# Sample states updated in four row groups, and the first mixing unit inside the scan's last step

**Profile.** The page is one execution under the profiler, slowest core; times in us unless marked ns, Lnnn a source line. Parts: engine busy times, 40 slices in busy tenths (PEclk is TensorE's granted clock), DMA queues, the critical chain, the costliest instruction groups (busy, mean ns, idle before and its releaser), DMA issues.

```text
span 1996.4 us, 39920 instructions
## 1 busy us (share of the span) xinstructions
PE 1960.8 (98%) x13684; PEld 1911.9 (96%) x13684; DVE 928.1 (46%) x1840; ACT 965.4 (48%) x1714; POOL 1244.4 (62%) x564
## 2 busy tenths in 40 slices
PE   8999999999999999999999999999999999999998
PEld 8999999999899999999999999899999999999997
DVE  4222047888646426221052210678885462364422
ACT  4334357777533444343354333677774334444432
POOL 5666764555566666667766677545555666666675
PEclk9999999999999999999999999999999999999999
DMA  4444433555544443444434444335555444434453
GB/s 172 147 137 153 158 117 110 175 168 173 163 153 148 140 147 111 142 137 157 154 113 144 147 154 158 103 113 175 173 176 164 142 142 147 154 110 147 147 166 113
DMA packets 87707, 292.08 MB, mean 146 GB/s; under 512 B 16336, under 2 KB 17488, under 8 KB 87632
## 3 DMA queue, kind: packets, MB, share of 16 engines
q1 hardware_dynamic: 68544, 249.13, 37.4%
q10 hardware_dynamic: 19088, 41.97, 6.0%
HBM read 269.11 MB, written 21.95 MB: 146 GB/s over the span
## 4 chain that ended last, share of the span: by engine, by line
PE 87%; DVE 5%; ACT 3%; issue 1%; DVEq 1%; DMA 1%; POOL 1%; ACTq 0%; SPq 0%; POOLq 0%
PE gb L1198 23%; PE gb L1202 23%; PE gb L1201 23%; PE gb L1214 2%; PE gb L1217 2%; PE gb L1221 2%; PE kb L1423 2%; DVE alo L833 2%; ACT ahi L516 1%; PE kb L1387 1%; PE kb L1380 1%; DVE x L855 1%; PE kb L1412 1%; POOL wlo L397 1%; PE kb L1405 1%
## 5 line engine op out<-in xcount | busy, mean ns | idle before, releaser
L397 POOL TENSOR_TENSOR wlo<-wraw,whi 128x1024 fp32r<-128x1024 f32 x474 | 1140.5, 2406 | 662.3 <-ACT whi L483 626.2
L1198 PE MATMUL gb<-ahi,whi 128*128 128x336 f32 (+1 forms) x1920 | 615.1, 320 | 5.1 <-ACT bc L583 3.7
L1202 PE MATMUL gb<-ahi,wlo 128*128 128x336 f32 (+1 forms) x1920 | 609.2, 317 | 0.0
L1201 PE MATMUL gb<-alo,whi 128*128 128x336 f32 (+1 forms) x1920 | 608.6, 317 | 0.0
L483 ACT ACTIVATE whi<-wraw 128x1024 fp32r<-128x1024 f32 x469 | 490.0, 1053 | 203.9 <-PE gb L1198 146.2
L1198 PE MATMUL gb<-bhi,whi 128*128 128x336 f32 (+1 forms) x1240 | 391.1, 315 | 1.1 <-DVE blo L1149 0.7
L1201 PE MATMUL gb<-blo,whi 128*128 128x336 f32 (+1 forms) x1240 | 388.9, 314 | 0.0
L1202 PE MATMUL gb<-bhi,wlo 128*128 128x336 f32 (+1 forms) x1240 | 388.9, 314 | 0.0
L1198 PEld LDWEIGHTS gb<-ahi,whi 128*128 128x128 f32 x1920 | 364.3, 190 | 9.3 <-ACT bc L583 5.3
L1201 PEld LDWEIGHTS gb<-alo,whi 128*128 128x128 f32 x1920 | 364.6, 190 | 0.0
L1202 PEld LDWEIGHTS gb<-ahi,wlo 128*128 128x128 f32 x1920 | 363.1, 189 | 0.0
(11 more groups left out here) (210 smaller groups left out, 2358.2 us busy)
## 6 DMA issues: line engine op xcount, KB each, us to landing
wraw<-wts SPq DMA_DIRECT2D x474, 512.0 KB, 3.2
ssm_o<-tail ACTq DMA_DIRECT2D x32, 576.0 KB, 4.1
st<-ssm_in ACTq DMA_DIRECT2D x32, 512.0 KB, 3.3
x<-x_in ACTq DMA_DIRECT2D x2, 672.0 KB, 5.2
pool_o<-tail ACTq DMA_DIRECT2D x2, 540.0 KB, 4.6
y<-fo ACTq DMA_DIRECT2D x4, 256.0 KB, 2.2
tail<-pst_in ACTq DMA_DIRECT2D x2, 480.0 KB, 6.2
cst<-cst_in SPq DMA_DIRECT2D x2, 288.0 KB, 3.7
```

Of the source, the lines that this page charges most:

```text
L397: pool.tensor_tensor(wlo[:, s, :], wraw[:, s, :], whi[:, s, :].bitcast(F32), ALU.subtract).then_inc(w_lo, 1)
L1198: ins = pe.matmul(gb[bank][:, 0:n], whi[:, slot, w], xh, start=first and j == 0, stop=False)
L1201: pe.matmul(gb[bank][:, 0:n], whi[:, slot, w], xl, start=False, stop=False)
L1202: ins = pe.matmul(gb[bank][:, 0:n], wlo[:, slot, w], xh, start=False, stop=last and j == tiles - 1)
```

**Old kernel.**

- time, median of 3 runs: 1997.44 us (1995.58 to 1997.53)
- the profiled execution's own time: 1998.15 us
- its span: 1996.4 us
- busy share of the span: TensorE / VectorE / ScalarE / GpSimd: 98% / 46% / 48% / 62%
- step of the scan, from one update to the next (chain of waits): 12.53 us
- granted TensorE clock from 335 to 520 us (scan of the first layer): 1.00
- granted TensorE clock from 520 to 545 us (its last step, start of mixing): 0.86
- busy VectorE / ScalarE from 335 to 520 us, of 185 us: 153.8 us / 142.5 us

**Computes.**

```python
def ssd_scan(xh, dt, a_neg, bm, cm, init, front, chunk):
    ...
    xdt = xc * dtc[..., None]
    ...
    y_intra = jnp.einsum('bcigr,bcjgrp->bcigrp', cb[..., None] * lmat, xdt)
    decay_end = jnp.exp(acum[:, :, -1:] - acum)
    cs = jnp.einsum('bcjgn,bcjgrp->bcgrpn', bc, xdt * decay_end[..., None])
    chunk_decay = jnp.exp(acum[:, :, -1])
    def step(s, inp):
        cs_c, d_c = inp
        return s * d_c[..., None, None] + cs_c, s
    ...

def mixer(h, ssm0, conv0, pool0, pos0, front, chunk, prm, l):
    ...
    y, new_ssm = ssd_scan(xs, dt, a_neg, bm, cm, ssm0.astype(f32), front, chunk)
    y = y + prm['d_skip'][l].astype(f32)[:, None] * xs
    y = rmsnorm(y * jax.nn.silu(z), prm['ssd_norm'][l])
    ssd_out = y @ prm['w_ssd_branch'][l]
    pooled, new_pool = multiscale_pool(u, pool0, pos0, prm['pool_w'][l], prm['pool_scale'][l])
    pool_out = pooled @ prm['w_pool_branch'][l]
    merged = jax.nn.sigmoid(g_ssd) * ssd_out + jax.nn.sigmoid(g_pool) * pool_out
    return merged @ prm['w_out'][l], new_ssm, new_conv, new_pool
```

**Patch.** x is kept with its sample tokens twice (400 columns instead of 336), so that a fourth transpose puts the sample tokens on all 128 partitions. The update is again 8 matmuls of 32 rows, now in four row groups, with two sequences for each group and one PSUM bank for each group; the state add on VectorE reads four banks with 256 columns each. x times decay has a fourth chunk, and B kept apart has two sequences for each row instead of eight. In a layer's last step the u unit of the mixing stage stands between the sample product and the chunk-state product, ScalarE copies the sample product out before the gate, and it splits the mixing stage's next two weight units behind the gate, before the rest of the step.

```diff
@@ -222,6 +222,7 @@
         ysb = sb("ysb", [P, P])
         st = sb("st", [P, SEQS * P])
         eab = sb("eab", [P, 2, T])
+        twice = sb("twice", [P, 2, SAMPLE + T])
 
         class Carve:
 
@@ -246,7 +247,10 @@
         c = Carve(flat(fo))
         cb = c.take(N_GROUPS, T)
         pst = c.take(2, P)
-        bm = c.take(SEQS, P, rows=SAMPLE)
+        bm = c.take(2, P)
+        xdec = c.take(4, P)
+        dtd = c.take(4, N_HEADS)
+        own_half = c.take(SEQS // 2, rows=SAMPLE)
 
         c = Carve(flat(sq))
         sp = c.take(6, DK)
@@ -262,7 +266,6 @@
         c = Carve(tail[0][:, :])
         bt = c.take(N_GROUPS, 3, P)
         bcur = c.take(3, P)
-        dtd = c.take(3, N_HEADS)
         c = Carve(tail[0][:, :])
         ph = c.take(KD, SEQS * PHIST)
         up = [c.take(PW) for _ in range(2)]
@@ -270,7 +273,6 @@
         c = Carve(tail[1][:, :])
         so = c.take(SO)
         xdt = c.take(3, P)
-        xdec = c.take(3, P)
         dt = c.take(3, N_HEADS)
         pso = Carve(tail[1][:, :]).take(KD, PKEEP)
         win = [flat(sq)[:, i * PW:(i + 1) * PW] for i in range(2)]
@@ -361,6 +363,14 @@
 
             return (fo, x) if without_meta(L, stat) else (x, fo)
 
+        def update_bank(r, left):
+
+            if r < 2:
+                return kb[2 + r]
+            if left == 0:
+                return (kb[0], gb[Z_BANK])[r - 2]
+            return gb[XS_BANK] if left == 1 and r == 3 else gb[r]
+
         def tri(c):
             return (C_TRI0 if c == 0 else C_TRI1)
 
@@ -577,10 +587,14 @@
                 act.activation(kept[:, SEQS * HIST:CKEEP], xp[:, CW - HIST:CW], ACT.Copy).then_inc(cso_done, 1)
                 bias = par[:, L, bass.ds(G_CB + c, 1)]
                 act.wait_ge(cv_in, L * NXBC + c + 1)
-                act.activation(seqs(dst[:, 0:SAMPLE], STEPS), seqs(cv[:, 0:CP], CSTRIDE)[:, :, 0:STEPS], ACT.Silu, bias=bias)
+                sample = seqs(cv[:, 0:CP], CSTRIDE)[:, :, 0:STEPS]
+                if copies == 1:
+                    act.activation(seqs(dst[:, 0:SAMPLE], STEPS), sample, ACT.Silu, bias=bias)
+                else:
+                    act.activation(dst[:, 0:copies * SAMPLE].rearrange("p (r b s) -> p r b s", r=copies, s=STEPS), rep(sample, copies, 1), ACT.Silu, bias=bias)
                 if more:
                     history(L, c + 1)
-                act.activation(dst[:, SAMPLE:T], cv[:, CP:CW - HIST], ACT.Silu, bias=bias).then_inc(xbc_done, 1)
+                act.activation(dst[:, copies * SAMPLE:(copies - 1) * SAMPLE + T], cv[:, CP:CW - HIST], ACT.Silu, bias=bias).then_inc(xbc_done, 1)
 
             def head_weights(L, t):
 
@@ -627,18 +641,18 @@
                     ahead(L, "ssd", 1 + 2 * q, 2 * t - 2 * q)
                     first_chunk_state(L, t)
                     exp_l(L, t + 1, 1 - q)
-                    silu_xbc(L, 2 * N_GROUPS + t + 1, xs[:, 1 - q, :], XS_BANK, rows)
+                    silu_xbc(L, 2 * N_GROUPS + t + 1, xs[:, 1 - q, :], XS_BANK, rows, 2)
                 z = z_at(t, last)
                 if last:
                     first_chunk_state(L, t)
-                else:
-                    evict_ys(L, t)
+                evict_ys(L, t)
                 ahead(L, "ssd", z_at(q, last), 2 * t - 2 * q)
                 act.wait_ge(g_out, L * N_G + M0["ssd"] + z + 1 + RING)
                 zb = gb[z_bank(last)][:, 0:T]
                 act.activation(zb, zb, ACT.Silu).then_inc(gate_done, 1)
                 if last:
-                    evict_ys(L, t)
+                    ahead(L, "mix", 0)
+                    ahead(L, "mix", 1)
                 else:
                     act.wait_ge(st_dec, L * KI + t + 1)
                     load_states(L, t + 1)
@@ -729,8 +743,9 @@
 
 
                 def gate(m, first):
-                    ahead(L, "mix", 0, 4 * m)
-                    ahead(L, "mix", 1, 4 * m)
+                    if not first:
+                        ahead(L, "mix", 0, 4 * m)
+                        ahead(L, "mix", 1, 4 * m)
                     if first:
                         root(L, ST_Y)
                     ahead(L, "mix", 2, 4 * m)
@@ -918,8 +933,13 @@
 
             def group_b_apart(g):
 
-                dve.tensor_tensor(bm[:, :, :], rep(bt[0:SAMPLE, g, 0, :], SEQS, 1), rep(con[0:SAMPLE, C_BLK:C_BLK + SEQS], P, 2),
-                                  ALU.mult).then_inc(bm_ready, 1)
+                half = SAMPLE // 2
+                dve.tensor_tensor(bm[0:SAMPLE, :, :], rep(bt[0:SAMPLE, g, 0, :], 2, 1), rep(own_half[:, 0:2], P, 2), ALU.mult)
+                for r in range(2):
+                    rows = slice(r * half, (r + 1) * half)
+                    ins = dve.tensor_tensor(bm[SAMPLE + r * half:SAMPLE + (r + 1) * half, :, :], rep(bt[rows, g, 0, :], 2, 1),
+                                            rep(own_half[rows, 2:4], P, 2), ALU.mult)
+                ins.then_inc(bm_ready, 1)
 
             def heads(ap, at=2):
 
@@ -937,11 +957,12 @@
 
                 dve.wait_ge(xt_full, L * KI + t + 1)
                 xt = kb[0][:, 0:3 * P].rearrange("p (c h d) -> p c h d", c=3, h=2)
+                xt4 = kb[0][:, 0:4 * P].rearrange("p (c h d) -> p c h d", c=4, h=2)
                 v = [b[:, :, :].rearrange("p c (h d) -> p c h d", h=2) for b in (xdt, xdec)]
                 dve.tensor_tensor(v[0], xt, heads(dt[:, :, bass.ds(2 * t, 2)]), ALU.mult)
-                dve.tensor_tensor(v[1], xt, heads(dtd[:, :, bass.ds(2 * t, 2)]), ALU.mult).then_inc(xd_done, 1)
-
-            def ssd_step(L, t, j, g, g_next, last):
+                dve.tensor_tensor(v[1], xt4, heads(dtd[:, :, bass.ds(2 * t, 2)]), ALU.mult).then_inc(xd_done, 1)
+
+            def ssd_step(L, t, j, g, g_next, last, left=None):
                 kt, q = L * KI + t, j % 2
                 if not last:
                     conv(L, 2 * N_GROUPS + t + 1, M0["ssd"] + 2 * t + 1, XS_BANK)
@@ -982,9 +1003,10 @@
 
                 dve.wait_ge(st_dec, kt + 1)
                 dve.wait_ge(su_full, kt + 1)
-                for b in range(2):
-                    cols = slice(b * 4 * P, (b + 1) * 4 * P)
-                    ins = dve.tensor_tensor(so[:, cols], so[:, cols], kb[2 + b][:, :], ALU.add)
+                for r in range(4):
+                    b0 = r % 2 * SEQS // 2 + r // 2 * 2
+                    cols = slice(b0 * P, (b0 + 2) * P)
+                    ins = dve.tensor_tensor(so[:, cols], so[:, cols], update_bank(r, left)[:, 0:2 * P], ALU.add)
                 ins.then_inc(so_done, 1)
                 dve.wait_ge(hi_done, L * N_HI + H_Y + t + 1)
                 dve.wait_ge(sq_done, L * N_SQ + S_Y + t + 1)
@@ -1074,11 +1096,18 @@
                 conv(L, 2 * N_GROUPS, M0["ssd"], XS_BANK)
                 dve.memset(bcur[:, 0, :], 0.0)
                 clear_acc()
+                dve.tensor_tensor(own_half[:, :], con[0:SAMPLE, C_BLK:C_BLK + SEQS // 2], con[0:SAMPLE, C_BLK + SEQS // 2:C_BLK + SEQS], ALU.add)
                 dve.wait_ge(bt_free, (L + 1) * N_GROUPS)
                 group_b(0)
+                dve.drain()
                 group_b_apart(0)
                 dve.wait_ge(dec_done, L + 1)
-                dve.tensor_tensor(dtd[:, :, :], dt[:, :, :], dec[:, 0:DK].rearrange("p (c h) -> p c h", c=3), ALU.mult)
+                dve.tensor_tensor(dtd[:, 0:3, :], dt[:, :, :], dec[:, 0:DK].rearrange("p (c h) -> p c h", c=3), ALU.mult)
+                dve.drain()
+                dve.tensor_copy(dtd[0:SAMPLE, 3, :], dtd[0:SAMPLE, 0, :])
+                for r in range(2):
+                    half = SAMPLE // 2
+                    dve.tensor_copy(dtd[SAMPLE + r * half:SAMPLE + (r + 1) * half, 3, :], dtd[r * half:(r + 1) * half, 0, :])
                 dve.drain()
                 times_dt(L, 0)
                 times_l(L, 0, 0)
@@ -1355,10 +1384,15 @@
             def x_token_major(L, t, q):
                 pe.wait_ge(xbc_done, L * NXBC + 2 * N_GROUPS + t + 2)
                 for c, (c0, n) in enumerate(CHUNKS):
-                    ins = pe.transpose(kb[0][:, c * P:(c + 1) * P], xs[:, q, c0:c0 + P], cc(C_ID))
-                ins.then_inc(xt_full, 1)
-
-            def ssd_step(L, t, q, g, first, last):
+                    pe.transpose(kb[0][:, c * P:(c + 1) * P], xs[:, q, SAMPLE + c0:SAMPLE + c0 + P], cc(C_ID))
+                pe.transpose(kb[0][:, 3 * P:4 * P], xs[:, q, 0:P], cc(C_ID)).then_inc(xt_full, 1)
+
+            def mix_unit(L, k, n):
+
+                room(L, M0["mix"] + 3 * k + n, 3)
+                unit(L, U0["mix"] + 4 * k + n, slot_of("mix", n), (U_BANK, GATE_BANK)[n], ahi, alo, 0, True, True)
+
+            def ssd_step(L, t, q, g, first, last, left=None):
                 kt = L * KI + t
                 n0 = CHUNKS[0][1]
 
@@ -1405,6 +1439,8 @@
                         ins = pe.matmul(kb[2][32 * a:32 * a + 2 * STEPS, 0:P], cm[:, a, r, :], st[:, b * P:(b + 1) * P],
                                         start=r == 0, stop=r == 1)
                 ins.then_inc(ys_full, 1)
+                if last:
```

(31 more changed lines are left out.)

**Forecast.** In the scan TensorE works without a gap, but a VectorE and ScalarE ring with 0.27 us to spare was taken to keep the step from shrinking. Sum: 1997.4 + 1.5 + 0.5 + 0.6 = 2000 us; range 1988 to 2005 us.

**Outcome.** About level: a run takes 0.24% more time than it did.

The changed kernel takes 2001.62 us (median of 20 runs, 1994.87 to 2005.48) against 1997.36 us before (20 runs, 1992.84 to 1998.77): a ratio of 1.0024, 95% interval 1.0016 to 1.0032, slower by 4.3 us. The profiled execution took 2005.06 us, so it shows more of the loss than the median (span 2003.3 us against 1996.4 us).

A forecast was written before the change was run, and what follows sets the result against it.

The forecast's parts named there:

- the ring: Scan step, VectorE and ScalarE beside TensorE: only gap 0.27 us, chain 0.31 us longer, so 0.05 us more a step.
- the group borders: Scan steps where the next group of heads begins: up to 1 us lost over the kernel.
- the u unit: Each layer's last step: fills TensorE's wait, but TensorE then idles some 4 us before the spread; even to 1 us lost.
- TensorE's own work: Scan step: update about 0.6 us instead of 1.16 us, fourth transpose costs 0.18 us; about 0.35 us less a step.
- The step does not follow: Scan: step time was not expected to shrink with TensorE's work; 0.05 us more a step.
- The sum: Whole kernel: 1997.4 + 1.5 + 0.5 + 0.6 = 2000 us, no change.
- the steps away from the borders: Scan steps inside a group of heads: 0.05 us more each, 1.5 us lost over the kernel.
- The likeliest case: Whole kernel: time within 0.2% of the kernel before, chance 0.42.

**Why the prediction was right in time and right on the ring, and wrong on the group borders.**

The change made the kernel 4.3 us slower (1997.36 to 2001.62 us, ratio 1.0024, interval 1.0016 to 1.0032). The main cause is in the part that spreads the update over four row groups: alone it takes 2000.76 us, ratio 1.0021. Most of it lies at the last group border of each layer: VectorE now needs three operations instead of one to set the next group's B apart (B with zeros where a token is not of the sequence), they meet a weight subtraction on GpSimd there, one of them takes 2.6 us instead of 0.42 us, and the two steps behind it (12 and 13 of 0 to 15) are 5.9 us longer over the two layers in the profiled execution. Some 1.5 us of that came in the second layer alone, with a lower granted clock behind the wait. With the same operations put about 1.2 us earlier, none takes over 0.42 us, those steps are 5.6 us shorter, the other borders 2.2 us longer, and the kernel is 3.0 us faster than the changed one. That would be small beside the gain that the change aims at, but both gains were held back: the steps by VectorE and ScalarE; and that of the u unit, the mixing stage's first weight unit now inside each layer's last step, by a wait in the mixing stage.

- *TensorE's own work shrinks by about 0.35 us a step.* It shrank by 0.27 us: with half of VectorE's state add left out a step takes 12.26 us, against 12.53 us before. From the update's start to that of the transposes it is 0.66 us instead of 1.10 us; the other 0.17 us are put down to the fourth transpose, by subtraction.
- *The step does not follow, because a ring of VectorE and ScalarE (from the y product over the state add, the weight split and the conv tile back to the next y product) has only 0.27 us to spare and gets 0.31 us longer.* This was right. In the changed kernel TensorE's weight load waits 0.23 to 0.33 us in a step for ScalarE's copy of the state products, and the step takes 12.49 us in the mean; with half of the state add left out the wait is gone and it falls to 12.26 us. The size was off by 0.1 us a step: 0.05 us more was forecast, 0.04 us less was measured. VectorE's operations came as priced: scaled x (x times decay) starts 0.60 us before its successor instead of 0.47 us, the state adds take 1.32 us instead of 1.19 us. So the ring had about 0.1 us more slack than its one listed gap; where, no run took apart.
- *Up to 1 us at the group borders.* This step failed. The borders and the steps behind them cost 8.4 us in the profiled execution (3.1 and 5.3 us in the two layers). The prediction priced the ring there, and the four earlier borders came to about 2.5 us, whose cause was not taken apart. It left out that B apart had been changed from one operation to three, and steps 12 and 13 cost the other 5.9 us. It was taken as equal work; that one of the three would start behind a GpSimd instruction was readable in the trace before, where GpSimd's subtraction at that place took 2.67 us instead of 2.39 us, behind VectorE's one operation of 1.22 us.
- *In the last step the u unit fills TensorE's wait, but the pool history (an input that VectorE's first mixing operation waits for) comes later, the spread (the product that brings the inverse root to all partitions) then stands behind VectorE at about 543 us with TensorE idle for some 4 us, and the lower clock follows: even, or 1 us lost a layer.* The mechanism was right: TensorE waited 4.65 and 3.02 us before the spread, and the granted clock was 0.83 from 540 to 560 us. The spread came at 545.47 us, since the pool history was copied 8.9 us after its load was issued (5.3 us before); the DMA engines were busy all that time, at 289 GB/s, so the load probably shared it with more weight loads. Alone this part is 0.9991 (0.9982 to 1.0000), 1.8 us faster, a little better than even; on top of the row groups it adds 0.6 us (1.0024 against 1.0021), and the intervals don't tell these apart. With the reciprocal that the spread needs put ahead of VectorE's wait for the pool history the changed kernel takes 1993.3 us, so 8.4 us were held back there.
- *The sum, 2000 us and no change.* The time fell within 1.6 us of it, but by terms that were off in both directions: the steps away from the borders came out 2.6 us lower than forecast (1.1 us gained instead of 1.5 us lost), the u unit's part by itself about 2 us lower, and the borders 8 us higher in the profiled execution (8.4 us instead of 0.5 us). That the sum came so close is in part luck. The likeliest case, within 0.2%, was missed by 0.04%.

With both losses taken away, the three operations put earlier and the reciprocal ahead of the pool history, the same change takes 1987.33 us (0.9954). Even then the scans are 3.7 us longer than before, so the four row groups pay nothing over the scans: TensorE was not what held the step once it was a little faster.

The Trainium skill, "SBUF — State Buffer", section "Who interferes with whom", states that a VectorE instruction with two SBUF inputs contends with a GpSimd instruction that reads SBUF, that the port pair which they share is an exclusive lock, and that the order of issue decides which of them is blocked. The traces agree in both orders: 2.61 us instead of 0.42 us for VectorE's second 32-row operation when GpSimd was first, 2.67 us instead of 2.39 us for GpSimd's subtraction when VectorE was first.

**What to carry to other kernels.**

When an engine is busy all the time, look for the ring beside it and its smallest gap before counting what a shorter operation gives: here 0.27 us of work left TensorE and 0.04 us left the step. When one operation of VectorE on SBUF is cut into several, check what GpSimd does at that time, since each new start can fall behind a whole GpSimd instruction. When work is moved ahead of a chain, follow that chain to the next place where the engine needs it; if only program order ties two things together (the reciprocal and the pool history), untie them in the same change.

**What the runs showed that was not expected.**

- Short waits can cost more than their length, and not each time. Behind the last border of the first layer step 13 took 13.00 us at a granted clock of 1.00 (494 to 508 us) in the changed kernel, and 15.79 us at 0.76 (494 to 508 us) in the kernel with the reciprocal moved; the idle times ahead of it were the same, 1.8 and 0.8 us. In the changed kernel's second layer it took 14.54 us behind 1.9 and 0.8 us.
- A copy of 128 x 120 elements from the pool history took 1.50 us (537.87 to 539.37 us) in the kernel before, while GpSimd ran a subtraction from 536.90 to 539.29 us, and 0.22 us in the changed kernel with GpSimd idle. So a copy with one input seems to wait for GpSimd too; no run here took that apart.
- The update in four row groups took 0.6 of its time in two (0.66 us against 1.10 us), not half. In both traces the matmuls start in rounds, one record of each row group in a round; a round takes 0.11 us but for the first and the last, which take about 0.21 us each. With four rounds instead of eight these two stay as they are.
